# A two-layer encoder step: order of mixes and takes in differential attention, an earlier weight split, and expert routing by ranks

## What was changed

In layer 0, `mix` of an item now comes before `take_o` of the item two earlier, and the split of the last output unit moves from behind the attention into its last items. In both layers the two experts are found by ranks: each expert of the chosen group counts how many of the four beat it. Filler counts are changed, the third tile's transposes go ahead of the second tile's logits, the low part of the second tile's rows (`low_parts(1)`) moves behind the first half of the pick, and for pair 0 ScalarE copies both halves of the slots and of their transposes. `C_TIE` adds a constant 4x4 table of which expert stands before which. The core of the diff:

```diff
@@ ScalarE, layer 0 attention
                         if j == FIRST_T + 1:
                             o_high(0)
+                    split_hi(OUT[l][3])
                     copy_dT(*its[-1])
...
                     if i == 4:
                         if l == 1:
                             split_hi(OUT[l][2])
-                        split_hi(OUT[l][3])
+                            split_hi(OUT[l][3])
@@ ScalarE, copy_slots(i) and slots_T(i)
                     A_(x_slots[:, 0:F], ps[:, 5, :], ACT.Copy).then_inc(L["slots_act"], 1)
+                    if i == 0:
+                        act.wait_ge(L["gathered"], B["gathered"] + 2)
+                        A_(x_slots[:, F:D], ps[:, 6, :], ACT.Copy).then_inc(L["slots_dve"], 1)
...
+                    if i == 0:
+                        act.wait_ge(L["slots_tr"], B["slots_tr"] + 2)
+                        A_(xT[:, 4:8, :].rearrange("p k n -> p (k n)"), ps[:, 6, :], ACT.Copy).then_inc(L["x_dve"], 1)
@@ TensorE
                 logits(0)
-                stay_busy(7, 6)
+                stay_busy(7, 5)
+                transposes(B, h2, "h_ready1", "tr1", tiles=(2,), spread=True)
                 logits(1)
-                transposes(B, h2, "h_ready1", "tr1", tiles=(2,), spread=True)
-                stay_busy(7, 2)
+                stay_busy(7, 1)
                 logits(2).then_inc(L["logits"], 1)
-                stay_busy(7, 10)
+                stay_busy(7, 7)
...
-                    ins = mm(out, before_r, sel[:, t, :], start=(t == 0), stop=True)
+                    ins = mm(out, before_r[0:ROWS[t], :], sel[0:ROWS[t], t, :], start=(t == 0), stop=True)
...
-                stay_busy(4, 3)
-                pe.wait_ge(L["h2lo"], B["h2lo"] + TILES)
+                stay_busy(4, 2)
+                pe.wait_ge(L["h2lo"], B["h2lo"] + 2)
...
-                        for t in range(TILES):
+                        order = (0, 2, 1)
+                        for t in order:
...
+                            if t == 1 and i == 0 and c == 0:
+                                pe.wait_ge(L["h2lo"], B["h2lo"] + TILES)
@@ VectorE
                 for j, p, t in its:
+                    if l == 0 and j >= 1:
+                        mix(j, p, t)
                     if j >= 2:
                         take_o(*its[j - 2])
-                    if l == 1 or j >= 1:
+                    if l == 1:
                         mix(j, p, t)
...
                 take_o(*its[-2])
+                if l == 0:
+                    split_lo(OUT[l][3])
...
                 low_parts(0)
-                low_parts(1)
...
-                first_of(oh, gl, gmx, t4, top1, 4)
-                K(v.tensor_scalar(pen, oh, -1.0, 1e30, ALU.add, ALU.mult))
-                K(v.tensor_tensor(me..., lg[:, :, 4:20]..., pen..., ALU.add))
-                K(v.tensor_reduce(v1, me, AX, ALU.max))
-                first_of(oh1, me, v1, t16, top1, EXPERTS)
-                K(v.scalar_tensor_tensor(ig2, oh1, -1e30, me, ALU.mult, ALU.add))
-                K(v.tensor_reduce(v2, ig2, AX, ALU.max))
-                first_of(oh2, ig2, v2, t16, top2, EXPERTS)
-                K(v.tensor_tensor(t16, oh1, oh2, ALU.add))
-                v.tensor_tensor(sel[:, :, :], t16, wide(valid, EXPERTS), ALU.mult).then_inc(L["selected"], 1)
-                v.tensor_tensor(dv, v2, v1, ALU.subtract).then_inc(L["logit_sb"], 1)
+                K(v.scalar_tensor_tensor(t4, gd, 0.0, prio..., ALU.is_equal, ALU.mult))
+                K(v.tensor_reduce(top1, t4, AX, ALU.max))
+                K(v.tensor_tensor(oh, t4, wide(top1, 4), ALU.is_equal))
+                K(v.tensor_tensor(part..., by_group(lg[:, :, 4:20]), each(oh), ALU.mult))
+                K(v.tensor_reduce(ing, part..., AX, ALU.add))
+                K(v.tensor_tensor(b4[:, :, :, 4:8], each(ing), own, ALU.is_equal))
+                K(v.tensor_tensor(b4[:, :, :, 4:8], b4[:, :, :, 4:8], tie..., ALU.mult))
+                K(v.tensor_tensor(b4[:, :, :, 0:4], each(ing), own, ALU.is_gt))
+                K(v.tensor_reduce(rank4, b4, AX, ALU.add))
+                K(v.tensor_scalar(t4, rank4, 2.0, None, ALU.is_lt))
+                v.tensor_tensor(in_group(sel[:, :, :]), each(t4), of_group, ALU.mult).then_inc(L["selected"], 1)
                 low_parts(2)
...
-                build_pick(0)
+                build_pick(0, (0,))
+                low_parts(1)
+                K(v.tensor_reduce(v1, ing, AX, ALU.max))
+                K(v.scalar_tensor_tensor(t4, rank4, 1.0, ing, ALU.is_equal, ALU.mult))
+                K(v.tensor_reduce(v2, t4, AX, ALU.add))
+                v.tensor_tensor(dv, v2, v1, ALU.subtract).then_inc(L["logit_sb"], 1)
+                build_pick(0, (2,))
...
-                copy_slots(0)
-                slots_T(0)
                 take_gates(0)
```

More of the change, by code:

```diff
@@ L86 @@
 C_SLOPE = C_ROW + 2 * TILES
-C_WIDTH = C_SLOPE + 16
+C_TIE = C_SLOPE + 16
+C_WIDTH = C_TIE + PER_GROUP * PER_GROUP
 KEYS = [128, 256, 576]
@@ L107, in constants @@
     c[:, C_SLOPE:C_SLOPE + 16] = 2.0 ** (np.arange(16) // 2 + 1)
+    e = np.arange(PER_GROUP)
+    c[:, C_TIE:C_WIDTH] = (e[None] < e[:, None]).reshape(1, -1)
     dist = np.zeros((P, BIAS), np.float32)
@@ L216, in build @@
         prio = cst[:, C_PRIO:C_PRIO + EXPERTS]
+        tie = cst[:, C_TIE:C_WIDTH].rearrange("p (a b) -> p a b", a=PER_GROUP)
         neghalf = sb("neghalf", [P, 24])
@@ L338, in build @@
         gmx, gsum, ptop, v1, v2, dv, e2, w1, w2, top1, top2 = (rt(3) for _ in range(11))
-        gd, ge, oh, pen, t4 = (rt(3, 4) for _ in range(5))
-        me, ig2, oh1, oh2, pos, t16, t16b, gate16 = (rt(3, EXPERTS) for _ in range(8))
+        gd, ge, oh, t4, ing, rank4, gate4 = (rt(3, 4) for _ in range(7))
+        part, pos, t16, gate16 = (rt(3, EXPERTS) for _ in range(4))
+        beaten = rt(3, 2 * EXPERTS)
         total = rt(1)
@@ L1470, in _ @@
                         mm(out, ones_r, sel[:, s, :], start=(s == 0), stop=False)
-                    ins = mm(out, before_r, sel[:, t, :], start=(t == 0), stop=True)
+                    ins = mm(out, before_r[0:ROWS[t], :], sel[0:ROWS[t], t, :], start=(t == 0), stop=True)
                 ins.then_inc(L["ranks"], 1)
                 for t in range(TILES):
-                    ins = mm(ps[:, 2, 0:16], ones_r, sel[:, t, :], start=(t == 0), stop=(t == TILES - 1))
+                    ins = mm(ps[:, 2, 0:16], ones_r[0:ROWS[t], :], sel[0:ROWS[t], t, :], start=(t == 0), stop=(t == TILES - 1))
                 ins.then_inc(L["ranks"], 1)
-                stay_busy(4, 3)
-                pe.wait_ge(L["h2lo"], B["h2lo"] + TILES)
+                stay_busy(4, 2)
+                pe.wait_ge(L["h2lo"], B["h2lo"] + 2)
                 def row_sums(i):
@@ L1496, in gather @@
                     for c in range(2):
-                        for t in range(TILES):
-                            ins = mm(ps[:, 5 + c, :], pick[:, t, cols], h2_hi[:, t, c * F:(c + 1) * F], start=(t == 0), stop=(t == TILES - 1))
+                        order = (0, 2, 1)
+                        for t in order:
+                            mm(ps[:, 5 + c, :], pick[:, t, cols], h2_hi[:, t, c * F:(c + 1) * F], start=(t == order[0]), stop=False)
+                            if t == 1 and i == 0 and c == 0:
+                                pe.wait_ge(L["h2lo"], B["h2lo"] + TILES)
                             if t < TILES - 1:
-                                mm(ps[:, 5 + c, :], pick[:, t, cols], h2_lo[:, t, c * F:(c + 1) * F], start=False, stop=False)
+                                ins = mm(ps[:, 5 + c, :], pick[:, t, cols], h2_lo[:, t, c * F:(c + 1) * F], start=False, stop=(t == order[-1]))
                         ins.then_inc(L["gathered"], 1)
@@ L1914, in _ @@
                             split_lo(OUT[l][2])
-                        split_lo(OUT[l][3])
+                            split_lo(OUT[l][3])
                     o_low(i)
@@ L1961, in _ @@
                 v.tensor_tensor(gd, gl, wide(gmx, 4), ALU.subtract).then_inc(L["logit_sb"], 1)
-                first_of(oh, gl, gmx, t4, top1, 4)
-                K(v.tensor_scalar(pen, oh, -1.0, 1e30, ALU.add, ALU.mult))
-                K(v.tensor_tensor(me.rearrange("p t (g e) -> p t g e", g=4), lg[:, :, 4:20].rearrange("p t (g e) -> p t g e", g=4),
-                                  pen.unsqueeze(3).to_broadcast([P, 3, 4, 4]), ALU.add))
-                K(v.tensor_reduce(v1, me, AX, ALU.max))
@@ L1967, in _ @@
-                first_of(oh1, me, v1, t16, top1, EXPERTS)
-                K(v.scalar_tensor_tensor(ig2, oh1, -1e30, me, ALU.mult, ALU.add))
-                K(v.tensor_reduce(v2, ig2, AX, ALU.max))
-                first_of(oh2, ig2, v2, t16, top2, EXPERTS)
-                K(v.tensor_tensor(t16, oh1, oh2, ALU.add))
-                v.tensor_tensor(sel[:, :, :], t16, wide(valid, EXPERTS), ALU.mult).then_inc(L["selected"], 1)
-                v.tensor_tensor(dv, v2, v1, ALU.subtract).then_inc(L["logit_sb"], 1)
+                dve.wait_ge(L["logit_sb"], B["logit_sb"] + 1)
```

(31 more changed lines are left out.)

## The program it belongs to

```python
def probs(c):
    logits = jnp.einsum('bqhd,bkhd->bhqk', q[:, qs:qe, :, c], keys[:, :ke, :, c])
    return masked_softmax(logits * scale + bias, mask)
diff_map = probs(0) - lam * probs(1)
o = jnp.einsum('bhqk,bkhe->bqhe', diff_map, vals[:, :ke])
...
def hier_moe(t, ...):
    group_prob = jax.nn.softmax(t @ w_group + b_group, axis=-1)
    p_top, g_idx = lax.top_k(group_prob, 1)
    expert_logits = (t @ w_expert + b_expert).reshape(n, N_GROUPS, EXPERTS_PER_GROUP)
    in_group = jnp.einsum('ng,nge->ne', one_hot(g_idx[:, 0], N_GROUPS), expert_logits)
    top_vals, top_idx = lax.top_k(in_group, TOP_K_IN_GROUP)
    w_sel = jax.nn.softmax(top_vals, axis=-1) * p_top
    gates = sum over the two of w_sel * one_hot(g_idx * EXPERTS_PER_GROUP + top_idx)
    for e in range(N_EXPERTS):
        hid = jax.nn.silu(t @ w_gate[e]) * (t @ w_up[e])
        y = y + gates[:, e:e + 1] * (hid @ w_down[e])
```

## Baseline

| What | Value |
|---|---|
| median of 3 runs | 966.93 us (966.21 to 966.98) |
| profiled execution | 963.09 us, span 961.0 us |
| granted clock of TensorE, mean | 0.993 |
| TensorE busy | 915.1 us (95%) |
| VectorE / ScalarE / GpSimd busy | 402.2 / 306.9 / 156.7 us |
| TensorE's share of the chain that ended last | 88% |
| VectorE's share of that chain | 6% |

### Its profile

The page is one execution under the profiler, slowest core; times in us unless marked ns, Lnnn a source line. Parts: engine busy times, 40 slices in busy tenths (PEclk is TensorE's granted clock), DMA queues, the critical chain, the costliest instruction groups (busy, mean ns, idle before and its releaser), DMA issues.

```text
span 961.0 us, 11879 instructions
## 1 busy us (share of the span) xinstructions
PE 915.1 (95%) x4620; PEld 560.7 (58%) x4620; DVE 402.2 (42%) x848; ACT 306.9 (32%) x627; POOL 156.7 (16%) x220
## 2 busy tenths in 40 slices
PE   3999989999999999999899999999999999999997
PEld 3878766777443444443478787777886444444443
DVE  4767466436122223223738554464435122222223
ACT  4544467614210111112434445464332111111110
POOL 3434332210000000000321344441010000000000
PEclk9999999999999999999999999999899999999999
DMA  9844641269799999999424563454867999999994
GB/s 317 267 132 149 201 141 56 83 250 402 275 422 420 420 421 421 417 408 421 152 94 132 159 185 101 143 141 156 335 257 284 402 421 420 421 420 420 421 421 191
DMA packets 56778, 271.55 MB, mean 283 GB/s; under 512 B 5840, under 2 KB 6080, under 8 KB 32144
## 3 DMA queue, kind: packets, MB, share of 16 engines
q1 hardware_dynamic: 47824, 242.65, 64.2%
q0 software_dynamic: 8896, 28.09, 9.2%
HBM read 260.95 MB, written 9.77 MB: 282 GB/s over the span
## 4 chain that ended last, share of the span: by engine, by line
PE 88%; DVE 6%; DMA 3%; ACT 2%; issue 1%; POOL 0%; SPq 0%; DVEq 0%
PE ps L1540 22%; PE ps L1558 12%; PE ps L1101 8%; PE ps L1102 7%; PE ps L1103 7%; PE ps L1572 2%; PE ps L1156 2%; PE ps L1157 2%; PE ps L1573 2%; PE ps L1321 2%; PE ps L1325 2%; PE ps L1514 2%; DMA w_raw<-in_moe_w_up 1%; DMA w_raw<-in_diff_w_in 1%; PE ps L1128 1%; PE ps L1498 1%
## 5 line engine op out<-in xcount | busy, mean ns | idle before, releaser
L1540 PE MATMUL ps<-w_extra,xT 128*64 128x512 f32 x512 | 162.6, 594 | 2.1 <-DMA w_raw<-in_moe_w_up 2.1
L1540 PE MATMUL ps<-w_raw,xT 128*64 128x512 f32 x320 | 142.0, 593 | 0.0
L1101 PE MATMUL ps<-w_hi,hT_hi 128*128 128x512 f32 x224 | 94.6, 422 | 6.2 <-DVE hT_lo L1685 5.9
L1663 DVE TENSOR_TENSOR w_lo<-w_raw,w_hi 128x2048 fp32r<-128x2048 f32 x33 | 75.1, 2288 | 55.7 <-ACT w_hi L764 55.7
L1102 PE MATMUL ps<-w_lo,hT_hi 128*128 128x512 f32 x224 | 89.4, 399 | 0.0
L1103 PE MATMUL ps<-w_hi,hT_lo 128*128 128x512 f32 x224 | 89.1, 398 | 0.0
L1540 PE MATMUL ps<-w_more,xT 128*64 128x512 f32 x192 | 85.1, 594 | 0.0
L1540 PEld LDWEIGHTS ps<-w_raw,xT 128*64 128x64 f32 x320 | 43.2, 137 | 71.2 <-issue 71.1
L1558 PE MATMUL ps<-w_extra,hidT 128*64 128x512 f32 x240 | 82.8, 596 | 0.0
L1540 PEld LDWEIGHTS ps<-w_extra,xT 128*64 128x64 f32 x512 | 50.2, 137 | 51.9 <-issue 51.7
L1558 PE MATMUL ps<-w_raw,hidT 128*64 128x512 f32 x168 | 75.7, 597 | 0.0
(11 more groups left out here) (297 smaller groups left out, 1629.9 us busy)
## 6 DMA issues: line engine op xcount, KB each, us to landing
w_extra<-in_moe_w_up SPq DMA_DIRECT2D x35, 1024.0 KB, 16.9
w_extra<-in_moe_w_down SPq DMA_DIRECT2D x30, 1024.0 KB, 17.6
w_extra<-in_moe_w_gate SPq DMA_DIRECT2D x29, 1024.0 KB, 16.7
w_raw<-in_moe_w_gate SPq DMA_DIRECT2D x25, 1024.0 KB, 16.4
w_raw<-in_moe_w_down SPq DMA_DIRECT2D x21, 1024.0 KB, 15.6
w_raw<-in_fox_w_in SPq DMA_DIRECT2D x16, 1024.0 KB, 5.3
w_raw<-in_moe_w_up SPq DMA_DIRECT2D x15, 1024.0 KB, 12.9
w_more<-in_moe_w_up SPq DMA_DIRECT2D x14, 1024.0 KB, 20.5
```

Of the source, the lines that this page charges most:

```text
L1101: mm(out, a_hi, b_hi, start=start, stop=False)
L1540: ins = mm(ps[j * CAP:(j + 1) * CAP, bank, :], xT[:, kb, j * CAP:(j + 1) * CAP], buffer(U.slot)[:, k * F:(k + 1) * F], start=(kb == 0), st ...
L1663: v.tensor_tensor(w_lo[:, U.slot, :], w_raw[:, U.slot, :], w_hi[:, U.hslot, :].bitcast(F32), ALU.subtract).then_inc(lo_ready, 1)
```

## Measured

Run time went down by 1.3%.

The changed kernel took 954.25 us (median of 4 runs, 950.28 to 959.85) beside 966.95 us for the kernel before (4 runs, 966.21 to 975.80): a ratio of 0.9866, 95% interval 0.9828 to 0.9904. Run again beside the kernel before (last experiment) it took 960.45 us (9 runs, 953.29 to 965.86), ratio 0.9922, interval 0.9888 to 0.9956.

The account below looks back on a forecast made before the run. TensorE was taken to set the end almost everywhere, so its waits count: 4 us from the loop, 2 from the split and 5.4 from routing make 11.4 us off 966.9, forecasting 955.5 us, between 950 and 961.

Parts of the forecast that it names:

- the loop: Layer 0's attention loop: mixing before taking the older output saves about 0.6 us per three items, 4 us over seven.
- the split: End of layer 0's attention: splitting the last output unit earlier removes TensorE's 2.23 us wait, 2 us gained.
- the routing: Routing in both layers: fewer fillers, fewer selection operations and slot copies on ScalarE save 2.7 us per layer, 5.4 in all.
- The opposite case: Layer 0's loop: VectorE waits 0.7 us for exponentials on each of 24 items, giving about 977 us; chance of slower 0.03.
- The cost set against it: End of layer 0's attention: splitting earlier, in gaps where ScalarE and VectorE idle, costs about 0.2 us of delay.
- The fillers and order ahead of the logits: Routing, each layer: two fewer filler products ahead of the last logits give 0.9 us.
- the shorter selection: Routing, first router operation to selection: VectorE's 22 small dependent operations become 14, saving about 1.5 us.
- The last term: Routing, after selection: gathered-slot copy (0.61 us) on ScalarE starts when the gather ends; gates come last, so only 0.3 us.
- the weight transfers would move along: Before each expert stage: weight transfers pause and restart when it frees buffers, so they should move along; no size given.

## Looking back

### Why the prediction was right, and what it left out

The forecast was 955.5 us, between 950 and 961, as a sum of three gains on TensorE's path: 4 us from the loop, 2 from the split, 5.4 from the routing. The medians came out at 954.25 us and, in a second set of runs, 960.45 us, beside 967 us before. **The main cause is that TensorE's path got shorter at these three places, by less waiting for VectorE and by fewer filler products, and no part gave back what another gained: at equal granted clock (by one straight line of time against mean clock through 100 runs) the kernel is 12.0 us faster (11.1 to 12.8, from 13 runs against 43), and the parts built one at a time are worth 4.2, 1.9 and 5.6 us.** A lower mean clock, which came with the fewer filler products, took about 2.4 us of that back. That the first median lies within 1.3 us of the forecast is in part luck: those four runs had a mean clock of 0.9878, the nine later ones 0.9840. Of the 4.8 us between the two means, 3.0 go with that clock; the other 1.8 have no cause on record.

- **The loop, forecast 4 us: right.** The forecast said that an item's mix need not wait for the take of an older output, so that items close up to TensorE's own busy time. With this part alone three items went from 7.80 us to between 7.02 and 7.17, with TensorE busy for 6.96 to 7.02, and the loop from 55.39 to 51.07 us. Six groups of three closed up and not seven, as counted: the last, where other work joins in, took 8.61 us in place of 8.68. The opposite case, that VectorE would stand on each item's exponentials, did not happen: a wait of 0.7 us per item would show in these groups, and they leave TensorE idle for at most 0.15 us in three items.
- **The split, forecast 2 us: right.** TensorE's 2.23 us wait for the low part of the last unit is gone; 1.74 us was gained. The cost set against it, 0.2 us of delay on ScalarE and VectorE, was 0.49 us, and the traces show it on GpSimd: a power operation that took 0.56 us in the four profiled runs without the early split took 2.47 us in the four with it, where it starts during VectorE's 2.28 us subtraction and ends 0.42 us behind it. TensorE then waited 0.71 us for the output normalized by it. What the two engines contend for is not shown by these runs. The Trainium skill, "SBUF — State Buffer", section "SBUF: two separate sides", says that VectorE and GpSimd share one port pair as an exclusive lock, held for a whole instruction, also when a VectorE operation with two SBUF inputs meets a GpSimd operation that reads SBUF; the four traces with this overlap agree, 2.47 us each.
- **The routing, forecast 2.7 us per layer: 2.4 us at full clock.** The fillers and order ahead of the logits gave 0.98 us (forecast 0.9), the shorter selection 1.71 (forecast 1.5). The last term failed: ScalarE's copies were to give 0.3 us after the selection, and 0.31 us was lost there. The forecast had the gates right as what comes last once the slot copy is off VectorE. It did not price what the same change puts ahead of them on VectorE, the low part of the second tile (1.22 us) and four small operations (0.68 us): the gates were done 7.28 us after the selection in place of 5.40, and the 1.57 us saved behind them (2.79 to 1.22) did not make up for that. With the low part put back ahead of the router, selection to first expert product fell from 8.50 to 7.80 us, and the gather and its copies were the end.
- **The clock: left out.** The forecast priced filler products only as time on the path. The three kernels with fewer fillers had a mean granted clock of 0.985 (27 runs), the four with the old counts 0.988 (73 runs). With the routing's change alone, the old filler counts brought the clock from 0.9843 to 0.9880, with 10 runs each, while the path grew by 2.7 us: the means are equal, 965.0 and 964.8 us. So fewer fillers bought nothing that ten runs each can show; what the routing gained in the mean, some 2.5 us, its other edits gave without them (2.7 us). That the count sets the clock rests on these means; the trace of one run speaks against it as the only cause (last section). For the whole kernel the sum closes: 12.0 us at equal clock, less 0.0030 of clock at 7.9 us per 0.01, is 9.6 us, and the means are 967.5 and 958.0 us.

That the weight transfers would move along held: from the first expert product of layer 0 to the copy of layer 1's transposed rows the two profiled runs differ by 1.1 us in 470, and the last expert stage by 0.2 us.

### What to carry to other kernels

Where the engine that sets the end waits for another one at each item, let that other engine do first what is waited for. Here the gain stayed, since the released engine set the end and the transfers restarted with it. When a piece of work is moved off a wait, look at what runs behind it on the same engine and beside it on its neighbours, and price that too. Filler on TensorE has a price on the path and may have a return in the clock: compare kernels at equal granted clock and by enough runs before taking it away.

### What the runs showed of the hardware

TensorE's granted clock fell to its lower level (0.50, 1.2 GHz) in stretches that differ from run to run of one kernel: the changed kernel's 13 runs lie between 0.978 and 0.992 and between 965.86 and 950.28 us. All four profiled runs of the three kernels with fewer fillers had such a stretch in or right behind one routing (a granted clock of 0.57 over 219 to 223 us and of 0.59 over 232 to 240 us in two of them), and none of the four profiled runs of kernels with the old counts had one there. What TensorE did before differs. In three of the four the clock fell behind the first place where a filler product is missing; in the fourth it fell between 219.0 and 219.5 us, while the first fillers of that routing, begun at 218.78, were still running, so up to there nothing was missing yet. A lower count can't have set that one by itself. A stretch early in layer 0's attention came with both kinds of kernel; one such group of three items took 10.19 us instead of 7.08. The Trainium skill, "TensorE: Matmul & The Clock Gate", section "What's actually happening", says that a gate sets this clock by how busy TensorE has lately been; the return of the mean clock with the filler, 0.9843 to 0.9880, agrees, and the single falls are not explained by these runs.
